# Modulation vectors of the second layer: from multiply-accumulate passes on VectorE to matmuls on TensorE

### What does this kernel compute?

```python
def ada_params(cond, w_mod, b_mod):              # cond (1, 1024), w_mod (1024, 3072)
    mod = jax.nn.silu(cond) @ w_mod + b_mod
    shift, scale, gate = jnp.split(mod[:, None, :], 3, axis=-1)
    return shift, scale, gate

for i in range(DEPTH):                           # DEPTH = 2
    sh_p, sc_p, gt_p = ada_params(c_ctx[None, :], w_mod[i], b_mod[i])
    sh_s, sc_s, gt_s = ada_params(c, w_mod[i], b_mod[i])
    hp = rmsnorm(xp, norm_g[i]) * (1.0 + sc_p) + sh_p
    hs = rmsnorm(xs, norm_g[i]) * (1.0 + sc_s) + sh_s
    ...                                          # even_mixer (i = 0), odd_mixer (i = 1)
    xp = xp + gt_p * yp
    xs = xs + gt_s * ys
```

### What does the change do?

The eight VectorE columns of each chunk become four sets of `cond_rows_times` on TensorE with 256 weight columns each, written to bank 7: after projections 0 and 1, after the first third of projection 3, and after projection 3. ScalarE copies each result row block to `mod_rows2`, and after projection 4 eight tiny matmuls against `sel` turn the rows into columns, to which VectorE adds the bias. The weights are stored transposed to that and loaded in 1 MB pieces (four per chunk, in place of eight of 512 KB), in another order among the loads. The broadcast conditioning vectors, their SiLU and their load are gone. The decay tables' load waits for the last weight set's use, which now comes ahead of the last projection.

```diff
-        cond_all = WR[:, 2048:4096]
-        wm_row, wm_dump = LATS[:, 0:D], WR[:, 4096:5120]
+        wm2 = split(WR[:, 2048:4096], KT)
+        mod_rows2 = LATS[:, 0:8 * P]
...
             def m_load(m, ahead, c):
-                src = T["w_mod2"][ahead:CA, m][bass.ds(c, 1)].rearrange("a p n -> p a n")
-                sp.wait_ge(wm_used, c * 8 + (4 + m + 8 * ahead))
-                sp.dma_start(wm_row.unsqueeze(1), src).then_inc(wm_in[0], 16)
+                src = T["w_mod2"][ahead:CA, m][bass.ds(c, 1)].rearrange("a p k n -> p a k n")
+                sp.wait_ge(wm_used, c * 4 + (4 + m + 4 * ahead))
+                sp.dma_start(wm2.unsqueeze(1), src).then_inc(wm_in[0], 16)
...
             with sp.Fori(0, CA - 1) as i:
+                w_load(3, 0, 0, i)
                 m_load(1, 0, i)
-                w_load(3, 0, 0, i)
+                w_load(4, 0, 1, i)
                 m_load(2, 0, i)
-                w_load(4, 0, 1, i)
+                w_load(2, 1, 2, i)
                 m_load(3, 0, i)
-                m_load(4, 0, i)
-                w_load(2, 1, 2, i)
-                m_load(5, 0, i)
                 w_load(0, 1, 3, i)
-                m_load(6, 0, i)
-                m_load(7, 0, i)
                 m_load(0, 1, i)
                 w_load(1, 1, 4, i)
...
-            sp.wait_ge(wm_used, 4 + 8 * CA)
+            sp.wait_ge(wm_used, 4 + 4 * CA)
             for a, b in ((0, 6), (6, 7), (7, 8)):
                 sp.dma_start(decay[a] if b == a + 1 else WR[:, 2048:5120], ...).then_inc(dec_in, 16)
...
                     for n in range(3):
+                        if j == 4 and n == 2:
+                            pe.wait_ge(mr_cp, c * 4 + 8)
+                        if j == 3 and n == 1:
+                            pe.wait_ge(mr_cp, c * 4 + 6)
+                            pe.wait_ge(wm_in[0], c * 64 + 64)
+                            pe.wait_ge(v_rel7, c + 2)
+                            cond_rows_times(7, wm2).then_inc(wm_used, 1)
                         last = product3(...)
                     last.then_inc(d_mm, 1)
+                    if j in (0, 1, 3):
+                        m = (0, 1, None, 3)[j]
+                        pe.wait_ge(wm_in[0], c * 64 + (32 + 16 * m))
+                        pe.wait_ge(mr_cp, c * 4 + (4 + m))
+                        if m < 2:
+                            pe.wait_ge(v_rel7, c + 1)
+                        if m == 0:
+                            pe.wait_ge(mod_made, c + 2)
+                        cond_rows_times(7, wm2).then_inc(wm_used, 1)
...
+                    if j == 4:
+                        for n in range(8):
+                            last = nc.tensor.matmul(bank[:, 7, 2 * n:2 * n + 2], mod_rows2[:, n * P:(n + 1) * P], sel[:, :], start=True, stop=True)
+                        last.then_inc(mod_T, 1)
...
+            pe.wait_ge(mod_made, 2 + CA)
...
-            act.wait_ge(vec_in, 48)
-            nc.scalar.activation(cond_all, cond_all, ACT.Silu).then_inc(cond_made, 1)
+            def mod_row(c, m):
+                act.wait_ge(wm_used, c * 4 + (5 + m))
+                nc.scalar.copy(mod_rows2[:, 2 * P * m:2 * P * (m + 1)], bank[:, 7, 0:2 * P]).then_inc(mr_cp, 1)
...
-            def mod_column(c, n):
-                dve.wait_ge(wm_in[0], c * 128 + (32 + 16 * n))
-                if n == 0:
-                    dve.wait_ge(mod_made, c + 2)
-                for g in range(2):
-                    last = stt(wm_row if g else wm_dump, wm_row, 1.0, cond_all[:, D * g:D * (g + 1)], ALU.mult, ALU.mult,
-                               accum_out=mod_part[:, n, g:g + 1])
-                last.then_inc(wm_used, 1)
...
-                dve.wait_ge(wm_used, c * 8 + (4 + 8))
-                tt_(modc[:, bass.ds(c * 2 + 16, 2), :], mod_part[:, 6:8, :], ...)
+                dve.wait_ge(mod_T, c + 2)
+                tt_(modc[:, bass.ds(c * 2 + 16, 2), :], split(bank[:, 7, 12:16], 2), ...)
```

More of the change, by code:

```diff
@@ L140, in build @@
         amax_part = sb("amax_part", 2 * PROMPT)
-        mod_part = split(amax_part[:, :], 8)
         wm = [split(H[:, 4096 * i:4096 * (i + 1)], KT) for i in range(4)]
         mod_rows = KR_[:, 2304:2304 + 2 * D]
-        cond_all = WR[:, 2048:4096]
-        wm_row, wm_dump = LATS[:, 0:D], WR[:, 4096:5120]
+        wm2 = split(WR[:, 2048:4096], KT)
+        mod_rows2 = LATS[:, 0:8 * P]
         hT = [split(H_r[:, a:a + KT * TOK], KT) for a in (0, H2)]
@@ L410, in m_load @@
             def m_load(m, ahead, c):
-                src = T["w_mod2"][ahead:CA, m][bass.ds(c, 1)].rearrange("a p n -> p a n")
-                sp.wait_ge(wm_used, c * 8 + (4 + m + 8 * ahead))
-                sp.dma_start(wm_row.unsqueeze(1), src).then_inc(wm_in[0], 16)
+                src = T["w_mod2"][ahead:CA, m][bass.ds(c, 1)].rearrange("a p k n -> p a k n")
+                sp.wait_ge(wm_used, c * 4 + (4 + m + 4 * ahead))
+                sp.dma_start(wm2.unsqueeze(1), src).then_inc(wm_in[0], 16)
             sp.wait_ge(l_mm, NT)
[L417 to L420, removed]
+            sp.dma_start(wm2, T["w_mod2"][0, 0]).then_inc(wm_in[0], 16)
             with sp.Fori(0, CA - 1) as i:
+                w_load(3, 0, 0, i)
                 m_load(1, 0, i)
-                w_load(3, 0, 0, i)
+                w_load(4, 0, 1, i)
                 m_load(2, 0, i)
-                w_load(4, 0, 1, i)
+                w_load(2, 1, 2, i)
                 m_load(3, 0, i)
-                m_load(4, 0, i)
-                w_load(2, 1, 2, i)
-                m_load(5, 0, i)
                 w_load(0, 1, 3, i)
-                m_load(6, 0, i)
-                m_load(7, 0, i)
                 m_load(0, 1, i)
                 w_load(1, 1, 4, i)
+            w_load(3, 0, 0, CA - 1)
             m_load(1, 0, CA - 1)
-            w_load(3, 0, 0, CA - 1)
+            w_load(4, 0, 1, CA - 1)
             m_load(2, 0, CA - 1)
-            w_load(4, 0, 1, CA - 1)
-            for m in range(3, 8):
-                m_load(m, 0, CA - 1)
-            sp.wait_ge(wm_used, 4 + 8 * CA)
+            m_load(3, 0, CA - 1)
+            sp.wait_ge(wm_used, 4 + 4 * CA)
             for a, b in ((0, 6), (6, 7), (7, 8)):
@@ L1266, in _ @@
                 act.sem_inc(s, 16)
-            act.wait_ge(vec_in, 48)
-            nc.scalar.activation(cond_all, cond_all, ACT.Silu).then_inc(cond_made, 1)
+            act.wait_ge(st_state, 32)
+            def mod_row(c, m):
+                act.wait_ge(wm_used, c * 4 + (5 + m))
+                nc.scalar.copy(mod_rows2[:, 2 * P * m:2 * P * (m + 1)], bank[:, 7, 0:2 * P]).then_inc(mr_cp, 1)
             def hyena_input(c, last):
@@ L1285, in hyena_input @@
                                          bias=col[:, bass.ds(c + (R_CB + m0), 1)]).then_inc(d_mid, 1)
+                    if j < 2:
+                        mod_row(c, j)
                 for odd in range(2):
@@ L1290, in hyena_input @@
                 w_split_hi(4, c, 1)
+                mod_row(c, 2)
                 act.wait_ge(d_mm, c * 5 + 4)
                 nc.scalar.activation(split(ga, 3), bank[:, 3:6, 0:T3], ACT.Silu).then_inc(d_rel[3], 1)
+                mod_row(c, 3)
                 act.wait_ge(v_T6, c * 2 + 2)
@@ L1588, in tap @@
                 return add(d[:, 1:3, 0], ps[:, 0:2, T3 - 1])
-            def mod_column(c, n):
-                dve.wait_ge(wm_in[0], c * 128 + (32 + 16 * n))
-                if n == 0:
-                    dve.wait_ge(mod_made, c + 2)
-                for g in range(2):
-                    last = stt(wm_row if g else wm_dump, wm_row, 1.0, cond_all[:, D * g:D * (g + 1)], ALU.mult, ALU.mult,
-                               accum_out=mod_part[:, n, g:g + 1])
-                last.then_inc(wm_used, 1)
             w_split_lo(0, 0)
-            dve.wait_ge(cond_made, 2)
             def hyena_input(c, final):
@@ L1607, in hyena_input @@
                     w_split_lo(j + 1, c)
-                    mod_column(c, (0, 2, 3)[j])
                     dve.wait_ge(d_mid, c * 3 + (j + 1))
@@ L1614, in hyena_input @@
                         tt_(vt, vt, u1, ALU.mult).then_inc(v_ready, 1)
-                    else:
-                        mod_column(c, (1, None, 4)[j])
                 w_split_lo(4, c)
-                mod_column(c, 5)
                 dve.wait_ge(d_rel[2], c + 1)
@@ L1621, in hyena_input @@
                 tt_(x0, x0, ga, ALU.mult).then_inc(xg_ready, 1)
-                mod_column(c, 6)
                 if not final:
                     w_split_lo(0, c + 1)
-                mod_column(c, 7)
-                dve.wait_ge(wm_used, c * 8 + (4 + 8))
-                tt_(modc[:, bass.ds(c * 2 + 16, 2), :], mod_part[:, 6:8, :],
+                dve.wait_ge(mod_T, c + 2)
+                tt_(modc[:, bass.ds(c * 2 + 16, 2), :], split(bank[:, 7, 12:16], 2),
                     col[:, bass.ds(c * 2 + (R_BMOD + 16), 2)].unsqueeze(2).broadcast_to([P, 2, 2]), ALU.add)
-                tt_(modc[:, bass.ds(c * 6 + 24, 6), :], mod_part[:, 0:6, :],
```

(4 more changed lines are left out.)

### What did one profiled run look like?

The page is one execution under the profiler, slowest core; times in us unless marked ns, Lnnn a source line. Parts: engine busy times, 40 slices in busy tenths (PEclk is TensorE's granted clock), DMA queues, the critical chain, the costliest instruction groups (busy, mean ns, idle before and its releaser), DMA issues.

```text
span 1359.0 us, 16899 instructions
## 1 busy us (share of the span) xinstructions
PE 1283.2 (94%) x6360; PEld 1011.8 (74%) x6360; DVE 769.1 (57%) x1126; ACT 405.9 (30%) x711; POOL 218.7 (16%) x164
## 2 busy tenths in 40 slices
PE   6698999999988998889999999999999999999997
PEld 2597999999972445665555555578899999999886
DVE  4712465564644399677778887855423333334643
ACT  2812211111113112244344444535432111112321
POOL 1411200000002200014555544600000000000000
PEclk9799999999998999999999999999999999999999
DMA  8311234334242002320000000032121101012511
GB/s 363 135 61 42 87 112 143 136 117 160 108 162 95 0 31 101 118 106 6 2 23 6 23 0 17 17 115 85 70 76 42 40 33 33 33 34 102 208 47 62
DMA packets 32606, 106.99 MB, mean 79 GB/s; under 512 B 3979, under 2 KB 8271, under 8 KB 31152
## 3 DMA queue, kind: packets, MB, share of 16 engines
q1 hardware_dynamic: 30832, 99.30, 20.3%
q10 hardware_dynamic: 1728, 7.08, 1.4%
HBM read 89.66 MB, written 16.66 MB: 78 GB/s over the span
## 4 chain that ended last, share of the span: by engine, by line
PE 81%; DVE 10%; issue 3%; DMA 3%; ACT 2%; POOL 1%; SPq 0%; DVEq 0%; PEld 0%; POOLq 0%; ACTq 0%; PEldq 0%
PE bank L563 44%; PE bank L1000 14%; PE bank L869 6%; PE bank L894 4%; DVE amax_part L1794 2%; PE bank L762 2%; DMA SCR<-x_sample_in 2%; PE bank L1072 2%; PE bank L850 1%; DVE amax_part L1796 1%; PE bank L828 1%; PE bank L705 1%; DMA WX<-decay_in 1%; POOL ssq L2054 1%; PE bank L905 1%
## 5 line engine op out<-in xcount | busy, mean ns | idle before, releaser
L563 PE MATMUL bank<-H_r,WR_r 128*128 128x384 f32 x1728 | 352.1, 336 | 1.2 <-DVE H_r L1972 1.2
L563 PEld LDWEIGHTS bank<-H_r,WR_r 128*128 128x128 f32 x1728 | 302.9, 188 | 2.7 <-DVE H_r L1972 1.5
L563 PE MATMUL bank<-H_r,SCR_r 128*128 128x384 f32 x480 | 161.3, 336 | 0.0
L2108 POOL TENSOR_TENSOR fw<-fw,SCR 128x1024 f32<-128x1024 f32 x54 | 131.2, 2430 | 65.6 <-ACT SCR L1401 64.9
L1401 ACT ACTIVATE SCR<-bank 128x512 f32<-128x512 f32 x144 | 83.2, 597 | 108.6 <-PE bank L869 80.9
L563 PE MATMUL bank<-H_r,WX_r 128*128 128x384 f32 x384 | 100.0, 341 | 6.9 <-ACT SCR L1299 3.7
L2054 POOL TENSOR_SCALAR ssq<-ssq 128x1 f32<-128x1 f32 (+1 forms) x35 | 15.8, 452 | 552.2 <-ACT bank L1135 453.3
L563 PEld LDWEIGHTS bank<-H_r,SCR_r 128*128 128x128 f32 x480 | 90.8, 189 | 0.0
L1000 PE MATMUL bank<-KV_r 128*128 128x512 f32 x256 | 80.9, 392 | 0.0
L894 PE MATMUL bank<-SCR 128*64 128x512 f32 x288 | 78.7, 616 | 0.0
L563 PEld LDWEIGHTS bank<-H_r,WX_r 128*128 128x128 f32 x384 | 70.3, 192 | 8.4 <-ACT SCR L1299 4.6
(11 more groups left out here) (324 smaller groups left out, 2183.4 us busy)
## 6 DMA issues: line engine op xcount, KB each, us to landing
LATS<-w_mod_in SPq DMA_DIRECT2D x32, 512.0 KB, 3.3
SCR<-w_in_in SPq DMA_DIRECT2D x20, 512.0 KB, 3.6
H<-w_mod_in SPq DMA_DIRECT2D x4, 2048.0 KB, 14.2
SCR<-x_sample_in SPq DMA_DIRECT2D x16, 512.0 KB, 15.0
WR<-w_io_in SPq DMA_DIRECT2D x16, 512.0 KB, 3.3
sp_rows<-SCR SPq DMA_DIRECT2D x9, 512.0 KB, 2.6
KV<-sp_rows SPq DMA_DIRECT2D x9, 512.0 KB, 8.4
H<-w_oe_in SPq DMA_DIRECT2D x2, 2048.0 KB, 12.7
```

The lines of the kernel that those rows point to most:

```text
L563: last = nc.tensor.matmul(out, l, r, start=(n == 0), stop=(n == len(pairs) - 1))
L2108: ptt(p_acc, pT[0] if kt == 1 else p_acc, pT[kt % 3], ALU.add).then_inc(p_added, 1)
```

### What were the times without the change?

| | |
|---|---|
| median of 3 runs | 1362.13 us (1361.13 to 1363.45) |
| profiled execution | 1361.13 us, span 1359.0 us |
| TensorE busy | 1283.2 us (94%) |
| VectorE busy | 769.1 us (57%), about 78 of it in the 64 `mod_column` passes of 1.22 us |
| ScalarE busy | 405.9 us (30%) |
| GpSimd busy | 218.7 us (16%) |
| mean DMA rate | 79 GB/s |
| mean granted TensorE clock | 0.982 |
| chain of work that ended last | TensorE 81%, VectorE 10%, DMA 3% |

### What happened to the run time?

Run time went up by 1.2%.

The changed kernel takes 1377.33 us (median of 4 runs, 1376.91 to 1379.94), against 1362.45 us (4 runs, 1361.13 to 1363.45) of the kernel before: ratio 1.0119, 95% interval 1.0107 to 1.0132, so 1.1 to 1.3% slower. The changed kernel has 19 executions on record in all, from 1376.71 to 1380.28 us; the experiments are compared with these too.

A forecast was written before the change was run, and what follows sets the result against it. TensorE was taken to bound the loop, busy 58.78 of 60 us. Sets 22.4 plus tiny matmuls 1.8 minus 6 gained behind the loop gave +18 us: 1380 us predicted, range 1370 to 1390, slower 0.94.

The forecast's parts named there:

- relief of VectorE buys nothing in the loop: Loop over channel chunks: taking 64 multiply-and-accumulate passes off VectorE gains nothing by itself, as TensorE is busy 58.78 of 60 us.
- The price of a set, put at 1.4 us: In the loop: each of 16 sets of eight 256-column matmuls adds 1.4 us on TensorE, 22.4 us in all.
- The route to "no change": Sets cost 0.9 us (14 in all), transposes hide, waits of 1.22 and 7.07 us vanish: about 1363 us; within 0.2% 0.03.
- The tiny matmuls, put at 0.6 us more per chunk: Eight take about 1.8 us, falling into TensorE's 1.2 us gate-evacuation wait; some 0.6 us is left three times, 1.8 us.
- The smaller risk: In the chunks: the clock falls after the tiny matmuls, adding several microseconds per chunk; no chance of its own given.
- Behind the loop, put at 6 us gained: Behind the loop: decay tables requested 12.5 us earlier, before the last projection, land under it; 6 us gained.
- the step that missed: After the loop: spill and filter matmuls hold VectorE some 4 to 5 us, hidden under three tiles TensorE does ahead.

### Why was the prediction right, and where its parts were off?

The forecast was 1380 us, slower, as the sum of 22.4 us for sixteen sets of matmuls, 1.8 for the tiny ones, and 6 us given back behind the loop. The kernel went from 1362.45 to 1377.33 us.

**The main cause.** The change moves work from an engine with time to spare to the one that sets the time. In the loop of the projections TensorE was busy for 58.78 of 60 us before, waiting only for one 1.2 us evacuation per chunk; each of the sixteen sets takes 1.00 us of it, and a chunk grew from 65.0 to 70.1 us, the whole loop by 19.45 us. Issuing every set twice added a further 14.9 us in the loop, 0.86 us for each second copy; leaving one matmul of eight in each set, with all loads and waits kept, took 6.7 us off the loop. So the sets are paid in full, mostly by their matmuls and not by the waits and loads round them. Behind the loop 5.0 us came back, since the decay tables (which the filters are multiplied by) could be requested earlier.

**That relief of VectorE buys nothing in the loop: right.** With VectorE's passes cut to 8 of their 1024 columns and nothing added to TensorE, a chunk still took 65.0 us. That kernel was 0.39% faster (interval 0.24 to 0.54%) than the kernel before; in its trace the gain lies behind the loop, where the gap to the first magnitude sum fell from 13.7 to 10.1 us.

**The price of a set, put at 1.4 us: too high.** It is 1.00 us plus some 0.1 us for the turn back to the projections, about 18 us for sixteen and not 22.4. The estimate halved the 2.47 us that a set with 512 columns took in the prologue and then added to it. A single matmul of a set with 256 columns costs 0.55 us, and all eight 1.00, because four of them run in different column groups at a time. Why a set took 2.47 us in the prologue, no run here shows; the granted clock was 1.00 there too, and the DMA share about 1.0. The route to "no change" that the prediction weighed, a set at 0.9 us with the waits of 1.22 and 7.07 us gone and some for the convolution taps as well, was nearer on the first two counts: 1.00 us, and 0.79 us left of the 7.07. It failed on the rest. There were no waits for taps to win back (TensorE's idle time in that window, 1.22 of 60 us, was the one evacuation), and the sixteen sets alone cost more than the waits.

**The tiny matmuls, put at 0.6 us more per chunk: right in the loop.** Eight of them take 1.68 us, of which 1.20 lie in the evacuation's wait: 0.48 us. The smaller risk, that the clock falls after them, did not come true in the chunks, where the projections follow at once: the window from 260 to 320 us is at 1.00. In this stretch a fall came once, behind the last chunk: the granted clock went to 0.77 and then to 0.50, that is 1.2 GHz, from 421 to 425 us, and three tiles' filter matmuls took 7.08 and not the 5.42 us that they took in the kernel before at 1.00. That the tiny matmuls are the cause is not shown. With one in place of eight (and the spill ahead of the loads) the clock stayed at 1.00 and the filter matmuls took 5.42 us; but with all eight and each set issued twice it stayed at 1.00 too, and they took 5.39 us. The Trainium skill ("TensorE: Matmul & The Clock Gate", Part 1) says that the clock gate follows how busy TensorE has been. The fall while TensorE waited 7.07 us in the kernel before agrees with that; the one here came behind a stretch that the profile counts as busy but for 0.59 us, in four of the five profiled kernels with all eight, and its cause stays open.

**Behind the loop, put at 6 us gained: 5.0, and the step that missed is here.** The mechanism was right: the tables were requested 12.7 us before the loop's end (2.0 in the kernel before) and landed under the last projection. With the early request for the decay tables undone the gap from the loop's end to the first magnitude sum was 15.0 us, and with it 10.1, against 13.7 in the kernel before. But the prediction took it that the spill (the store of the gated rows to memory) and the filter matmuls would hold VectorE for 4 to 5 us and that this would hide under the tiles that TensorE makes ahead. VectorE started 7.0 us after the loop's end, because the spill took 6.9 us, with 1.5 MB of loads issued within 0.4 us of it. The profile before had the same store at 7.9 us in the same place, and at 2.8 us inside the loop:

```profile
sp_x_rows<-SCR ACTq DMA_DIRECT2D x1, 576.0 KB, 7.9
```

With those loads issued behind it, it landed in 2.9 us. Even that shortened the gap by only 0.2 us in the trace, since the filter matmuls at half clock were the next limit. With the spill first, the clock at 1.00 and seven of eight tiny matmuls left out it was 7.7 us, 6.0 less than in the kernel before. The clock alone would not have helped: with each set issued twice the filter matmuls ran at full clock, the spill took 8.3 us, and the gap was 11.5 us. So the gap gave back 3.6 us and not 6. The other 1.4 us the prediction had not counted: TensorE waits 0.79 and not 7.07 us, its clock doesn't fall in that wait, and the matmuls right behind it are that much shorter. The price of a fourth group of tiny matmuls, behind the last chunk, was left out as well; it moved the filter matmuls 1.0 us later, under the wait for the spill.

In the spans' time the sets were put some 4.4 us too high and the gain 1.0 us too high, and 2.6 us came in places that the prediction didn't price (0.75 ahead of the loop, 1.8 behind the filters' start). These have opposite signs, so the sum of 18 beside 17.0 us is better than its parts, and in that it was lucky; the range of 1370 to 1390 us didn't depend on it.

What stays open: the 0.75 us ahead of the loop and the 1.8 us after the filters' start, where the two kernels do the same; the cause of the clock's fall behind the last chunk; and whether putting the spill first gains more than the 0.2 us of the trace (4 us by the ratios, with times that overlap the changed kernel's).

### What carries over to other kernels?

Before moving work to TensorE, ask in that stage how long it is idle; where it is busy for 98%, even 1 us of well-packed matmuls per step is paid in full, while 68 us of VectorE work cut away bought nothing inside the loop. Look at what ends last behind the loop as well: a load that waits for a buffer's last use gave 5 us back here when its last use came earlier, and then the next limit (a store in the crowd of loads, then matmuls at a lowered clock) showed at once. When a store gates the next stage, look at which bulk loads are issued beside it; here it landed 4 us earlier without them, though the stretch gained only 0.2 us by it. And before calling the cause of a clock's fall known, look for a run with the same instructions ahead and no fall.

### What did the runs show of the hardware?

- A float32 matmul with 32 output columns and 256 moving columns cost 0.55 us alone; eight in four column groups 1.00 us; sixteen 1.86 us.
- Eight float32 matmuls with 2 moving columns and 128x128 weights took 1.68 us between two projections at a granted clock of 1.00, 0.21 us each, while a projection's matmul with 384 columns took about 0.17 us (12.5 us for 72).
- Behind the last chunk, after those eight and 0.59 us of idle time, the clock fell to 0.50 in four of five profiled kernels while TensorE was already at 512-column matmuls (twelve records in 7.08 us) and stayed at 1.00 in the fifth (5.39 us); with one in place of the eight and 1.10 us of idle time it stayed at 1.00 in the one execution profiled.
- The two records of the first magnitude sum took 1.79 to 1.87 us after TensorE had waited 3.47, 3.84, 5.63 and 7.07 us, and 1.02 us after waits of 0.53 to 1.03 us.
- A 576 KB store took 2.9 us from issue to landing alone and 6.9 to 8.3 us beside 1.5 MB of loads.
